# Three input-projection segments of 4, 6 and 6 k tiles instead of two of 8, with 512-column feature jobs

**Profiler page.** The page is one execution under the profiler, slowest core; times in us unless marked ns, Lnnn a source line. Parts: engine busy times, 40 slices in busy tenths (PEclk is TensorE's granted clock), DMA queues, the critical chain, the costliest instruction groups (busy, mean ns, idle before and its releaser), DMA issues.

```text
span 1209.0 us, 15438 instructions
## 1 busy us (share of the span) xinstructions
PE 1122.9 (93%) x6131; PEld 966.9 (80%) x6131; DVE 843.3 (70%) x676; ACT 486.8 (40%) x492; POOL 19.5 (2%) x21
## 2 busy tenths in 40 slices
PE   0479999999999898999999999999999999999996
PEld 0479988789878676888888888888888888888884
DVE  4876869998998996875655565656565655555675
ACT  2234333553653344544333444333444333443442
POOL 2000000000000000100000000000000000000000
PEclk9779999998999899999999999999999999999998
DMA  9989988998898887476765667666666666565541
GB/s 361 398 300 333 366 304 306 345 345 310 293 353 334 303 290 243 143 240 213 274 225 193 184 199 247 239 221 195 184 191 250 242 216 200 177 205 175 184 163 69
DMA packets 164441, 302.67 MB, mean 250 GB/s; under 512 B 5040, under 2 KB 97840, under 8 KB 155824
## 3 DMA queue, kind: packets, MB, share of 16 engines
q1 hardware_dynamic: 163168, 298.08, 71.0%
q10 hardware_dynamic: 832, 2.93, 0.6%
q0 software_dynamic: 400, 1.10, 0.2%
HBM read 299.98 MB, written 2.10 MB: 250 GB/s over the span
## 4 chain that ended last, share of the span: by engine, by line
PE 77%; DVE 14%; issue 5%; DMA 2%; ACT 1%; ACTq 0%; DVEq 0%
PE ps_job L735 19%; PE ps_job L757 13%; PE ps_job L758 13%; PE ps_job L759 13%; PE ps_job L738 9%; DVE acc L981 5%; DVE w_lo L1034 4%; PE ps_job L726 3%; PE ps_job L727 2%; PE ps_job L728 2%; PE ps L712 2%; DMA stage<-in_w_ada 1%; DMA cst<-in_consts 1%; ACT w_hi L435 1%; DVE small L1081 1%
## 5 line engine op out<-in xcount | busy, mean ns | idle before, releaser
L1034 DVE TENSOR_TENSOR w_lo<-stage,w_hi 128x2048 fp32r<-128x2048 f32 x186 | 426.1, 2291 | 240.3 <-ACT w_hi L435 240.3
L435 ACT ACTIVATE w_hi<-stage 128x2048 fp32r<-128x2048 f32 x186 | 356.1, 1914 | 520.8 <-PE ps_job L759 319.4
L735 PE MATMUL ps_job<-act_hl,w_hi 128*128 128x512 f32 x1024 | 322.2, 396 | 1.6 <-DVE w_lo L1034 1.1
L738 PEld LDWEIGHTS ps_job<-act_hl,w_lo 128*128 128x128 f32 x1024 | 192.4, 188 | 45.3
L738 PE MATMUL ps_job<-act_hl,w_lo 128*128 128x256 f32 x1024 | 201.2, 278 | 0.0
L757 PE MATMUL ps_job<-w_hi,hid_hl 128*128 128x512 f32 x512 | 200.9, 392 | 0.0
L758 PE MATMUL ps_job<-w_lo,hid_hl 128*128 128x512 f32 x512 | 199.3, 389 | 0.0
L759 PE MATMUL ps_job<-w_hi,hid_hl 128*128 128x512 f32 x512 | 199.3, 389 | 0.0
L981 DVE SCALAR_TENSOR_TENSOR acc<-stage,small,acc 128x2048 f32<-128x2048 f32 x80 | 187.7, 2347 | 5.2 <-DMA stage<-in_w_ada 2.9
L735 PEld LDWEIGHTS ps_job<-act_hl,w_hi 128*128 128x128 f32 x1024 | 156.0, 189 | 2.4 <-DVE w_lo L1034 1.3
L726 PE MATMUL ps_job<-act_hl,w_hi 128*128 128x256 f32 x416 | 120.7, 290 | 9.5 <-DVE act_hl L1048 9.5
(11 more groups left out here) (157 smaller groups left out, 725.1 us busy)
## 6 DMA issues: line engine op xcount, KB each, us to landing
stage<-in_w SPq DMA_DIRECT2D x128, 1024.0 KB, 5.4
stage<-in_w_ada SPq DMA_DIRECT2D x80, 1024.0 KB, 6.8
stage<-in_w_in SPq DMA_DIRECT2D x42, 1024.0 KB, 6.3
stage<-in_w_out SPq DMA_DIRECT2D x16, 1024.0 KB, 6.5
gate_rows<-in_w_ada SPq DMA_DIRECT2D x16, 1024.0 KB, 7.4
x_sb<-in_x ACTq DMA_DIRECT2D x1, 2048.0 KB, 15.4
out_y<-f_acc SPq DMA_DIRECT2D x3, 512.0 KB, 4.2
acc<-in_g_final POOLq DMA_DIRECT2D x1, 1024.0 KB, 12.9
```

The source lines that it names most:

```text
L435: nc.scalar.activation(w_hi[:, ring, :], stage[:, slot, :], ACT.Copy).then_inc(hi_ready, 1)
L735: nc.tensor.matmul(ps_job[:, 2 * pair + e, :], w_hi[:, ring, ws], act_hl[:, kt, :], start=(kt == 0), stop=False)
L738: last = nc.tensor.matmul(ps_job[:, 2 * pair + e, T:2 * T], w_lo[:, ring, ws], act_hl[:, kt, 0:T], start=False, stop=(kt == KT - 1))
L1034: nc.vector.tensor_tensor(w_lo[:, ring, :], stage[:, slot, :], w_hi[:, ring, :].bitcast(F32), ALU.subtract).then_inc(lo_ready, 1)
```

**Old kernel.**

- executions: 1208.08, 1208.84, 1595.84 us
- profiled execution / its span: 1210.79 / 1209.0 us
- TensorE busy: 1122.9 us (93%)
- VectorE busy: 843.3 us (70%)
- ScalarE busy: 486.8 us (40%)
- HBM read: 299.98 MB, 250 GB/s over the span
- first product of the projection (L726): 69.9 us
- key and value spread of the second half (L769): 201.4 us
- first retention product (L823), at the first output group: 363.0 us

**Task.**

```python
mod = c @ w_ada + b_ada                      # 2048 x 12288: sh1, sc1, gt1, sh2, sc2, gt2
h = rmsnorm(x, g_mix) * (1 + sc1) + sh1
proj = h @ w_in                              # 2048 x 5376: q, k, v | q_ret, k_ret, v_ret, gate
ya = sliding_window_attention(q, k, v, sinks) * beta_attn
yr = silu(gate) * head_group_norm(retention(q_ret, k_ret, v_ret), g_ret)
x = x + gt1 * (concat(ya, yr) @ w_out)       # 2048 x 2048
h2 = rmsnorm(x, g_ffn) * (1 + sc2) + sh2
x = x + gt2 * (square(relu(h2 @ w1)) @ w2)   # 2048 x 8192, 8192 x 2048
out = rmsnorm(x, g_final)
```

**Change tried.** The projection runs in three segments of 4, 6 and 6 k tiles. The first 16 `w_ada` tiles are 2 x 512 columns wide, the next two times 16 are 2 x 768. Feature jobs other than the 128 + 128 columns of keys and values are 512 columns wide (two PSUM banks) and split in groups of 4 or 3 k tiles; there are 10, 21 and 23 groups. One gate job covers the first two segments, and one value job the last two, as one sum. Feature results beyond the first segment are added by VectorE. Modulation of the second and third segment is done by ScalarE, not VectorE.

```diff
+SEGMENTS = [(0, 4), (4, 6), (10, 6)]
+CHUNKS = [(0, 2), (2, 2), (4, 3), (7, 3), (10, 3), (13, 3)]
...
+Q_JOBS = [("wide", Q0 + TOK_COLS * n) for n in range(2)]
+QK_JOBS = [("wide", QR0 + TOK_COLS * n) for n in range(4)]
...
+JOBS = over([KV_JOB] + Q_JOBS + QK_JOBS + GR_JOBS[:1] + VR_JOBS, *SEGMENTS[0])
+J_A = len(JOBS)
+JOBS += over([KV_JOB], *SEGMENTS[1]) + over(GR_JOBS[1:], 0, 10) + over(Q_JOBS + QK_JOBS + GR_JOBS[:1] + VR_JOBS[:1], *SEGMENTS[1])
+J_B = len(JOBS)
+JOBS += over([KV_JOB] + Q_JOBS, *SEGMENTS[2]) + over(VR_JOBS[1:], 4, 12) + over(QK_JOBS + GR_JOBS + VR_JOBS[:1], *SEGMENTS[2])
...
+PIECES = {4: (4,), 6: (3, 3), 8: (4, 4), 10: (3, 3, 2, 2), 12: (3, 3, 3, 3)}
...
+SUM_AFTER = [None, G_A - 4, G_B - 5]
...
 def tiles_before(g):
-    return KT + min(KT, (7 * g + 6) // 8) + min(3 * KT, max(0, (g - SUM_FROM) * 4 // 3))
+    middle = max(0, (g - G_B + 5) * 5 // 4)
+    return KT + min(KT, (16 * g + 6) // 7) + min(KT, max(0, g - G_A + 1)) + min(3 * KT, middle)
...
+            def modulate(s):
+                act.wait_ge(mod_ready, s + 1)
+                k0, nk = SEGMENTS[s]
+                for k in range(k0, k0 + nk):
+                    nc.scalar.activation(xn_T[:, k, :], xn_T[:, k, :], ACT.Identity,
+                                         bias=shift1[:, k:k + 1], scale=scale1[:, k:k + 1]).then_inc(h_ready, 1)
...
-            sum_mod(0, 0, 0)
+            sum_mod(ACC_OF[0], 0, 0, 2 * SEGMENTS[0][1])
...
+            def wide_group(k0, n, ring, pair, first_group, last_group):
+                for k in range(n):
+                    a_hi, a_lo = act_hl[:, k0 + k, 0:T], act_hl[:, k0 + k, T:2 * T]
+                    for e in range(4):
+                        o = ps_job[:, 2 * pair + e // 2, e % 2 * T:(e % 2 + 1) * T]
+                        ws = slice(k * TOK_COLS + e * P, k * TOK_COLS + (e + 1) * P)
+                        opens, closes = first_group and k == 0 and e % 2 == 0, last_group and k == n - 1
+                        nc.tensor.matmul(o, w_hi[:, ring, ws], a_hi, start=opens, stop=False, skip_group_check=True)
+                        nc.tensor.matmul(o, w_hi[:, ring, ws], a_lo, start=False, stop=False, skip_group_check=True)
+                        last = nc.tensor.matmul(o, w_lo[:, ring, ws], a_hi, start=False, stop=closes, skip_group_check=True)
+                last.then_inc(group_used, 1)
...
             for n in range(KT):
                 sum_tile(n)
-                if n == 6:
+                if n == 9:
                     dve.wait_ge(squares, 2)
                     link(row_norm(sq_sum[:, 0:2], 1))
...
                 dve.wait_ge(group_used, FIRST[j + 1])
-                if nk == KT:
-                    nc.vector.tensor_copy(result_of(j), psum_of(j)).then_inc(evacuated, 1)
-                else:
-                    if j == J_B:
-                        dve.wait_ge(evacuated, J_B)
-                    dst = tmp[:, :, :] if j == J_B else result_of(j)
-                    nc.vector.tensor_tensor(dst, psum_of(j), result_of(j), ALU.add).then_inc(evacuated, 1)
+                if FIRST_PART[j - 1]:
+                    dve.wait_ge(evacuated, j)
+                dst = tmp[:, :, :] if j == J_B else result_of(j)
+                nc.vector.tensor_tensor(dst, psum_of(j), result_of(j), ALU.add).then_inc(evacuated, 1)
```

More of the change, by code:

```diff
@@ L46 @@
 HALF = KT // 2
[L49 to L67, removed]
+SEGMENTS = [(0, 4), (4, 6), (10, 6)]
+CHUNKS = [(0, 2), (2, 2), (4, 3), (7, 3), (10, 3), (13, 3)]
+CHUNKS_BEFORE = [sum(k < k0 for k, _ in CHUNKS) for k0, _ in SEGMENTS] + [len(CHUNKS)]
@@ new lines, with over @@
+KV_JOB = ("feat", KV0)
+Q_JOBS = [("wide", Q0 + TOK_COLS * n) for n in range(2)]
+QK_JOBS = [("wide", QR0 + TOK_COLS * n) for n in range(4)]
+GR_JOBS = [("tok", GR0 + TOK_COLS * n) for n in range(2)]
+VR_JOBS = [("tok", VR0 + TOK_COLS * n) for n in range(2)]
+def over(jobs, k0, nk):
+    return [(kind, c0, k0, nk) for kind, c0 in jobs]
+JOBS = over([KV_JOB] + Q_JOBS + QK_JOBS + GR_JOBS[:1] + VR_JOBS, *SEGMENTS[0])
+J_A = len(JOBS)
+JOBS += over([KV_JOB], *SEGMENTS[1]) + over(GR_JOBS[1:], 0, 10) + over(Q_JOBS + QK_JOBS + GR_JOBS[:1] + VR_JOBS[:1], *SEGMENTS[1])
@@ new lines, with pieces @@
+J_B = len(JOBS)
+JOBS += over([KV_JOB] + Q_JOBS, *SEGMENTS[2]) + over(VR_JOBS[1:], 4, 12) + over(QK_JOBS + GR_JOBS + VR_JOBS[:1], *SEGMENTS[2])
+J_BQ, J_BGR = J_B + 1, J_B + 8
+J_OA = len(JOBS)
+JOBS += [("out_attn", TOK_COLS * n, 0, KT // 2) for n in range(STRIPS)]
+J_OR = len(JOBS)
+JOBS += [("out_ret", TOK_COLS * n, KT // 2, KT // 2) for n in range(STRIPS)]
+J_MLP = len(JOBS)
+PIECES = {4: (4,), 6: (3, 3), 8: (4, 4), 10: (3, 3, 2, 2), 12: (3, 3, 3, 3)}
+def pieces(j):
+    kind, _, k0, nk = JOBS[j]
+    sizes = (nk,) if kind == "feat" else PIECES[nk]
+    return [(k0 + sum(sizes[:q]), n) for q, n in enumerate(sizes)]
@@ L68 @@
+N_GROUPS = [len(pieces(j)) for j in range(J_MLP)]
+FIRST = [sum(N_GROUPS[:j]) for j in range(J_MLP + 1)]
 LAST_GROUP = [f - 1 for f in FIRST[1:]]
-G_B, G_OA = FIRST[J_B], FIRST[J_OA]
+FIRST_PART = [j < J_OA and JOBS[j][2] == 0 for j in range(J_MLP)]
+G_A, G_B, G_OA = FIRST[J_A], FIRST[J_B], FIRST[J_OA]
+SEG_START = [0, G_A, G_B]
+SUM_AFTER = [None, G_A - 4, G_B - 5]
 SH2_PAIR = 5
@@ L232, in group_source, with group_width, tile_width @@
         def group_source(j, q):
[L234 to L238, removed]
+            kind, c0, _, _ = JOBS[j]
+            k, n = pieces(j)[q]
+            w = w_out_v if j >= J_OA else w_in_v
+            return w[:, k:k + n, c0:c0 + (FEAT_COLS if kind == "feat" else TOK_COLS)]
+        def group_width(g):
+            j = max(j for j in range(J_MLP) if FIRST[j] <= g)
+            return pieces(j)[g - FIRST[j]][1] * (FEAT_COLS if JOBS[j][0] == "feat" else TOK_COLS)
+        def tile_width(n):
+            return 2 * SEGMENTS[n // KT][1] * P if n < 3 * KT else D
         def banks(j):
@@ L252, in psum_of @@
             b = banks(j)
+            if JOBS[j][0] == "wide":
+                return ps_job[:, b[0]:b[1] + 1, :].rearrange("p b (k n) -> p (b k) n", k=2)
             return ps_job[:, b[0], :].rearrange("p (k n) -> p k n", k=2) if len(b) == 1 else ps_job[:, b[0]:b[1] + 1, :]
@@ L260, in result_of @@
             if c0 < KV0:
-                return q_T[:, c0 // P:c0 // P + 2, :]
-            if kind == "feat":
-                return qk_ret[:, (c0 - QR0) // P:(c0 - QR0) // P + 2, :]
+                return q_T[:, c0 // P:c0 // P + 4, :]
+            if kind == "wide":
+                return qk_ret[:, (c0 - QR0) // P:(c0 - QR0) // P + 4, :]
             if c0 < GR0:
                 return v_ret[:, (c0 - VR0) // TOK_COLS, :, :]
-            return gate[:, :, c0 - GR0:c0 - GR0 + TOK_COLS]
+            return gate[:, (c0 - GR0) // TOK_COLS, :, :]
         def pair_at(g, step):
@@ L280, in load_group @@
                     sp.wait_ge(lo_ready, read)
-                sp.dma_start(stage[:, slot, :].rearrange("p (k n) -> p k n", k=src.shape[1]), src).then_inc(stage_full[slot], 16)
+                dst = stage[:, slot, 0:src.shape[1] * src.shape[2]].rearrange("p (k n) -> p k n", k=src.shape[1])
+                sp.dma_start(dst, src).then_inc(stage_full[slot], 16)
             sources = [group_source(j, q) for j in range(J_MLP) for q in range(N_GROUPS[j])]
             for i, (what, n) in enumerate(ITEMS):
-                if what == "tile" and n < 2 * KT:
-                    k, c0 = n % KT, n // KT * (D // 2)
-                    src = w_ada[0, k * P:(k + 1) * P, :].rearrange("p (v n) -> p v n", v=6)[:, 0:2, c0:c0 + D // 2]
+                if what == "tile" and n < 3 * KT:
+                    k, (k0, nk) = n % KT, SEGMENTS[n // KT]
+                    src = w_ada[0, k * P:(k + 1) * P, :].rearrange("p (v n) -> p v n", v=6)[:, 0:2, k0 * P:(k0 + nk) * P]
                 elif what == "tile":
-                    k, c0 = n % KT, MOD_UNITS[n // KT - 2][0]
+                    k, c0 = n % KT, MOD_UNITS[n // KT - 3][0]
                     src = w_ada[0, k * P:(k + 1) * P, c0:c0 + D].rearrange("p (a n) -> p a n", a=1)
@@ L373, in zero, with start_segment @@
                 pool.wait_ge(acc_zeroed, zeroed)
-            for a in range(2):
+            def start_segment(s):
+                a, (k0, nk) = ACC_OF[s], SEGMENTS[s]
                 zero(a)
-                load_bias(acc[0:1, a, 0:D // 2], SH1 + a * (D // 2), a)
-                load_bias(acc[0:1, a, D // 2:D], SC1 + a * (D // 2), a)
+                load_bias(acc[0:1, a, 0:nk * P], SH1 + k0 * P, a)
+                load_bias(acc[0:1, a, nk * P:2 * nk * P], SC1 + k0 * P, a)
+            start_segment(0)
+            start_segment(1)
             nc.gpsimd.memset(ones[:, :], 1.0).then_inc(ones_set, 1)
@@ L441, in static_group, with modulated_head @@
                 item = ITEM_OF_GROUP[g]
[L442 to L448, removed]
+                round_group(g, item % SLOTS, g % 2, item // SLOTS + 1, group_width(g))
+            def modulate(s):
[4 more added lines that the diff above has]
```

(101 more changed lines are left out.)

70 lines of the change are left out of this document (34 added, 36 removed).

**Forecast.** VectorE's tile sums bound the opening; behind it DMA, then VectorE, not TensorE. Terms -28 (earlier start) + 28 (more VectorE work) - 13 (less idle time) = -13 us, carried to the end: 1196 us, range 1177 to 1214 us.

**After the run.** The kernel needs nearly the same time, 0.34% less.

The changed kernel takes 1205.04 us (median), against 1209.28 us before: a ratio of 0.9966 (95% interval 0.9955 to 0.9977), 4 us less. The forecast was 13 us less. One execution of the kernel before, at 1595.84 us, is left out of the ratio.

The account below looks back on a forecast made before the run.

Parts of the forecast that it names:

- 28 us earlier first product: End of the opening: half-wide tiles, fewer partition sums and less modulation let products begin at about 42 us, not 69.92.
- 28 us more for VectorE: Between first product and output projection: tile sums moved from the opening, two sums per result and fixed cost, less modulation.
- 13 us less idle time: VectorE over the projection: a third of about 40 us idle goes, as wider rows and an earlier start help transfers.
- The tile sums ended near 36 us: Opening, VectorE: sixteen sums of about 1.2 us from 12.5 us on were to end near 36 us.
- The two sums per result: Projection, VectorE: two sums per result in place of one add cost about 10 us, at 1.21 us for 1024 columns.
- the modulation moved off it: Projection: ScalarE's modulation takes 4 us off VectorE.
- 19 us that left the opening: Half of the first tiles' sums, 16 x 1.17 = 19 us of VectorE, comes back inside the projection.
- some fixed cost of narrower tiles: Projection, VectorE: twelve more groups and sixteen more tiles add some 3 us of fixed cost.
- transfers that run ahead: Projection: wider rows and an earlier start were to let transfers run ahead, the reason given for 13 us less idle time.
- TensorE isn't the limit behind the opening: Behind the opening: DMA busy 0.95 in the first half, VectorE 57.08 of 60 us in the second, limit instead of TensorE.
- That transfers pace the second and third segment: Projection, rival theory of the experiments: halving bytes alone should give 30 us less or more, below 1176 us; no chance given.
- The fear that short groups would lower TensorE's clock: Projection: waits between short bursts lower the granted clock, segment changes stall TensorE; about 1222 us; no separate chance given.

**Why the prediction was wrong in size.**

The forecast was 13 us less, as the sum of a 28 us earlier first product, 28 us more for VectorE to do before the retention, and 13 us less idle time of VectorE there. Measured: 4 us less (1205.04 against 1209.28 us; ratio 0.9966, 0.9955 to 0.9977). The direction held. Two terms were mis-sized, both to the forecast's disadvantage, and the sum charged each microsecond of VectorE the same, which the runs don't bear out.

**Main cause of the outcome.** The first product comes 24.9 us earlier. Cut at equal weights, 10.4 us of that are lost in the first segment (the first four k tiles) and 13.0 us in the third (the last six); 2.1 us come back in the second, and 3.6 us are left when the retention begins. In the third segment VectorE is busy for 146.55 of 150.5 us. Against the kernel before at the same 17.25 MiB of weights it has 16.6 us more to do there: four more `w_ada` tile sums (9.4 us), wider sums of partial results (3.0 us) and about 3.5 us of attention. Three runs show that this is the limit. Cutting the sums of partial results made that segment 7.3 us shorter for 10.5 us of VectorE. Halving the later tiles and their sums made it 16.0 us shorter, until TensorE was busy for 133.59 of 134.5 us; halving bytes alone did nothing. Moving five tile sums behind it made it 11.7 us shorter.

**An earlier first product, 28 us forecast: 24.9 us.** The step held, 3 us short. The tile sums ended near 36 us as forecast (36.06), but the partition sums began 2 us later: they also wait for the turned `x`, whose last copy ends at 37.95 us. That an earlier first product is worth its time is shown too: with half the columns of the opening's tiles left out of the kernel before, and nothing else changed, the first product came 20.1 us earlier and the time fell by 18.8 us to 1191.0 us.

**28 us more for VectorE: the step that failed, 34.3 us measured.** Between first product and retention VectorE is busy for 286.6 us instead of 252.3. The two sums per result were priced rightly (23.3 instead of 13.7 us, 9.6 more against 10 forecast), and so was the modulation moved off it (3.8 us against 4). The tile sums were not: 142.6 instead of 117.3 us, 25.3 more. The forecast counted 19 us that left the opening and some fixed cost of narrower tiles, but not that the new order pulls two further tiles (36 of the 48 later ones instead of 34, 4.7 us) ahead of the retention. The fixed cost came out at 4.7 us, against some 3 forecast: 1.8 us in the narrower tiles and 2.9 us in the weight splits. Part of what was pulled ahead comes back: the output projection behind the retention took 119.8 instead of 122.0 us.

**13 us less idle time: held in number**, 27.8 instead of 40.8 us. The reason given for it, transfers that run ahead, isn't shown: with half the bytes of the third segment's and the later tiles the idle time was 30.6 us, no less. Why it fell stays open. In the profiled executions the sum is -24.9 + 34.3 - 13.0 - 2.2 = -5.8 us, as in the spans. Busy and idle time make up the whole by definition, so that the sum closes says nothing about causes.

**What the sum hid.** It gave each microsecond of VectorE the same price, on the ground that TensorE isn't the limit behind the opening. The runs gave it several. In the third segment it cost about 0.7 to 0.9 us (7.3 for 10.5, 11.7 for 12.4), until TensorE took over. In the second, where TensorE is busy for 92.65 of 96.7 us, it cost little or nothing: with the modulation put back on VectorE the time was 1204.2 us, no slower, so that part of the change brought nothing measurable. With 6.2 us of sums cut there, first and second segment together took 164.3 us, against 163.9.

In the first segment the ground itself was wrong: in the kernel before, at the same weights, TensorE was busy for 56.78 of 56.8 us, ScalarE waited 34.9 us for it, and from 80 to 100 us it got through 169 products, as many as in the fullest windows of the changed kernel. In the changed kernel TensorE stood idle for 6.2 of 67.2 us, waiting for weight remainders, at the end of a chain in which ScalarE waited 30.0 us for weights to land. More landed there: 338 GB/s over 67.2 us are 22.7 MB, against 17.8 MB before, as sixteen tiles now fall due within ten groups. Another 2.6 us of the 10.4 are the second segment's partition sums, which the kernel before ran later. Whether the 6.2 us are owed to the rate of transfers isn't shown, as the DMA queue itself waited 60.4 us for VectorE to free slots; no run changed the first segment alone.

**The rivals.** That transfers pace the second and third segment is refuted: with half the bytes of the third segment's and all later tiles the DMA share fell from 0.99 to 0.83 and from 0.94 to 0.73 there, and the time stayed at 1205.2 us. The fear that short groups would lower TensorE's clock came true in small: the granted clock was 0.94 in the third segment, against 0.98 before at the same weights. But it went with VectorE's load, not with the groups: where five tile sums had been moved away, with the same short groups, it was 0.99, TensorE was busy for 134.42 us instead of 140.17 and idle for 4.4 us instead of 10.3.

The Trainium skill ("VectorE: DVE Perf Modes", section "Mode 1× (REGULAR) — the baseline", the clock under "Specifications") has a two-tensor fp32 operation at one result per cycle of a 0.96 GHz engine, 1.07 us for 1024 columns by estimate. The trace agrees, at 1.217 us with its fixed cost. Two sums of 512 columns, as before, took 0.683 us each, so the wider sum saves only about 0.15 us.

**What to carry to other kernels.**

When work leaves an opening, ask in which later stretch it lands, and what that stretch waits for: price it there, and not by the sum over all stretches. Cut both traces at equal work done and follow the lead from cut to cut; it shows the stretch that eats it. A busy DMA share of 0.94 proves no limit: halving the bytes alone left the time at 1205.2 us, and halving the vector work with them brought it to 1179.5 us.

**What the runs showed of the hardware.**

With rows of 2 KB for the weights and 3 KB for the tiles, the first segment's transfers ran at 383 to 397 GB/s when DMA was fully busy (60 to 100 us of the changed kernel, in windows of 10 us); the first half of that:

```profile
60.00:80.00 20.00, 17.71 (x146) 17.31 (x144) 17.23 (x10) 8.48 (x6) 0.00 (x0) 1.00 1.04 395
```

The first half of the projection in the kernel before, with 1 KB rows for the weights and 4 KB rows for the tiles, had 330 GB/s with a share of 0.97:

```profile
80.00:100.00 20.00, 20.00 (x169) 20.00 (x168) 16.17 (x8) 7.84 (x8) 0.00 (x0) 1.00 0.97 330
```

Row length wasn't changed by itself, so this is a difference that goes with it, not one shown to be its effect. The Trainium skill ("Perfetto Trace Analysis", section "Roofline") puts the practical ceiling of a single active core near 120% of 358 GB/s, about 430 GB/s by estimate. The traces stay below it: the highest rate of the windows read is 410 GB/s, in the opening of the kernel before (20 to 40 us).
